# Weighing gathered expert rows one turn sooner in a woven two-block kernel

## The chip, the cores and the metric

The kernel runs on one core of a Trainium2 chip. The metric is device microseconds (us) of one execution; lower is better. The core has these engines: PE (matmuls; PEld is its weight load), DVE (vector), ACT (scalar), POOL (GpSimd) and SP (which here only issues the loads of weights). Each engine runs its own list of instructions in order and waits on semaphores; 16 DMA engines move data for all of them.

## The reference

Two transformer-like blocks follow each other on 512 positions of width 1024, in float32. The part of the first block that matters here is its last step, a mixture of 16384 small experts:

```
q         = h @ w_pq                       # 8 heads, two halves each
top 16 of 128 sub-scores per half, top 16 of the 16*16 sums per head   -> expert_idx, gates
act       = gelu(sum_d u[expert_idx] * h) * gates        # per position, head, pick
out       = sum over heads and picks of act * v[expert_idx]
```

So each position picks 8*16 = 128 experts, and for each of them one row of `u` (1024 numbers) and one row of `v` (1024 numbers) are fetched by index. The second block, on the 512 positions and 16 meta tokens, is a SwiGLU, a mixer (a retention with 4 heads and a sparse attention with 8 heads, merged by gates, with output products), a second SwiGLU and a norm. Its attention is causal, so its first half of positions can be computed before the first block has finished the second half.

## The kernel before, in words

**Weights.** All weights are cut into 682 slabs of 128 x 1024 floats (0.52 MB). SP loads each into one of 6 raw buffers (line 693). ACT rounds it (line 1479), DVE makes the remainder (line 2339), and PE multiplies in three products (high*high, high*low, low*high; line 735). A usual slab costs PE 24 matmuls of 256 or 272 columns, 8 steps of three; the third slab of each SwiGLU down product has 6 steps. The rounded slabs have a ring of READY = 4 places, so ACT may round slab t+3 only after the first matmul of slab t has ended (`act.wait_ge(slab_used, ...)`).

**Turns.** One slab of the second block is one turn t, counted from 0 in each half of the positions. BLOCK2 = 261 turns make a half: turns 0 to 43 are the up and gate products of the first SwiGLU, 44 to 67 its down product, 68 to 121 the index and retention part up to its last head, 122 to 152 gates, the retention's output product and attention values, 153 to 176 the attention heads, 177 to 192 the two output products of the mixer, 193 to 236 up and gate of the second SwiGLU, 237 to 260 its down product.

**The weave.** The gathers of the experts are cut into picks: one indirect DMA by POOL (line 3326) fetches, for 64 positions and two picks of each, 128 rows of `u` and `v` together, 128 x 2048 floats (1.05 MB). There are 512 picks, in 8 groups of 64. The first 256 run beside the rest of the first block. The last 256 (the second half of the positions) are woven into the turns of the second block's first half. They share SLOTS = 7 row buffers. For each pick the steps are: POOL gathers into a slot, once its last use is over (`uv_used`); DVE takes the dot product (`dot`, line 2646); ACT computes gelu, gate and a scaled diagonal (`coefficient`, lines 1793, 1798, 1805); PE weighs the `v` row by the diagonal into PSUM (`weigh`, line 1093), two picks at a time. Two picks in each run of three go to PE; the third is added by DVE (`add_row`, line 2802), on its own schedule `rows_by`. Where a group of 64 ends, PE and DVE add up and turn the sums (`add_sums`, line 2818; `turn_rows`, line 1106; `add_rows`), and the next group may not start on PE before the turn TURN + 3 (`held`).

**Who does what when.** The schedule is written into the order of each engine's instructions. `woven_by(t)` says how many picks are dotted by the end of turn t: t + 4 in the first SwiGLU, with one more for every fifth turn from turn 68 to 192. In its turn t, DVE makes the remainder of slab t+3 and then takes the dots up to `woven_by(t)`; ACT rounds slab t+3 and then does coefficients up to `woven_by(t - 1)`. PE, before slab t, weighs up to `added_by(t)`. Two places on PE weigh outside `slab()`: `fill()`, ahead of each attention head's scores, and `filled_norm`, which calls `fill(2)` and `fill(1)` around the first matmuls of a norm; both name how many turns behind they go.

**In-order neighbours.** In a SwiGLU's down product, DVE drains the PSUM bank of three slabs (line 2900) after its three turns; ACT squares the result (line 1878) before it goes on to the rounding and the coefficients of its next turn. In the mixer's last product the drain is line 3247, after two turns.

Of the kernel before, what the change touches and what calls it, by code (L numbers as in the profile page):

```python
# [186 lines left out]
BLOCK2 = 4 * FT + 2 * 3 * KT + 5 + 12 * RET_HEADS + 6 * KT + 3 * ATT_HEADS  # L187
# [15 lines left out]
def woven_by(t):  # L203

    if t < 0:
        return 0
    mixing = min(max(t + 1 - UP_AND_DOWN, 0), BLOCK2 - 2 * UP_AND_DOWN)
    return min(WOVEN, t + 4 + mixing // 5)


def turn_after(n):

    return next(t for t in range(BLOCK2) if woven_by(t - 3) >= n)


BOUNDS = [GROUP * (j + 1) for j in range(WOVEN // GROUP)]
TURN = [turn_after(n) for n in BOUNDS]
assert TURN[-1] + 4 < BLOCK2, TURN


def held(n, t):

    for bound, turn in zip(BOUNDS, TURN):
        if n > bound and t < turn + 3:
            return bound
    return n


def added_by(t, behind=3):

    return held(woven_by(t - behind), t)

# [115 lines left out]
def build(nc, slabs_d, xT_d, memT_d, metaT_d, vecs_d, consts_d, consts16_d, subk_d, wi_d, peer_uv_d, out_d,  # L348
          n_slabs):
    ctx = ExitStack()  # L350
    with ctx:
# [350 lines left out]
        def _(pe):  # L702
# [432 lines left out]
            def fill(behind=2):  # L1135


                if place[0] < BLOCK2:
                    weigh_to(added_by(place[0], behind))
# [9 lines left out]
            def slab():  # L1149

                t = place[0]
                place[0] += 1
                if t < BLOCK2:
                    weigh_to(added_by(t))
                    if t - 2 in TURN:
                        turn_rows(list(sums_at), acc.take())
                return Slab()
# [2331 lines left out]
```

## Time and profile before

| what | value |
|---|---|
| three timed runs | 3561.25, 3564.4, 3567.08 us (median 3564.4) |
| the profiled execution | 3561.25 us, of which the span of its instructions 3559.4 us |
| PE busy | 3168.9 us, 89% of the span |
| DVE busy | 2555.5 us, 72% |
| ACT busy | 1520.6 us, 43% |
| POOL busy | 808.9 us, 23% |
| DMA moved | 923.56 MB, mean 259 GB/s |
| mean granted PE clock | 0.965 of full speed |

A row of the table is the time in which that engine worked on anything; they overlap. The span runs from the first instruction to the last; 1.85 us of the profiled execution lie outside it. The woven turns 0 to 229 of the first half lie between about 1470 and 2580 us of the span.

### The profile page before, as it was taken

The numbers are of one execution on the slowest core, as the hardware profiler recorded it, in microseconds if no ns is written. First come the engines' busy times: TensorE is split into PE (matmuls) and PEld (weight loads), VectorE is DVE, ScalarE is ACT, GpSimd is POOL, SyncE is SP. The second block draws the span as 40 slices with busy tenths as digits, with TensorE's granted clock in tenths as the row PEclk, the third lists the DMA queues.
The fourth block names the chain that finished last, engine by engine and source line by source line (L and its number), as shares of the span: only waits on it lengthen the run. The fifth ranks groups of instructions, "written<-read, shape, count | busy, mean of one in ns | idle before, by whom it ended". The sixth has DMA issues, their size and how long they took to land.

```text
span 3559.4 us, 50298 instructions
## 1 busy us (share of the span) xinstructions
PE 3168.9 (89%) x18818; PEld 2492.1 (70%) x18818; DVE 2555.5 (72%) x4577; ACT 1520.6 (43%) x3103; POOL 808.9 (23%) x577
## 2 busy tenths in 40 slices
PE   7998889978787777799989998888999999999898
PEld 6886669844342111488766776666799988998898
DVE  6998243687776878688777777878867576768665
ACT  3222234245443333455444454545545443444443
POOL 1001236124444756233222232122200000000000
PEclk9999999989999999899899999989999999999999
DMA  3332224569999999699888999879956844453465
GB/s 124 95 94 77 71 83 143 180 257 416 409 418 411 417 401 415 268 417 416 334 341 327 339 389 399 309 282 361 373 180 186 269 138 131 134 182 106 143 188 155
DMA packets 185564, 923.56 MB, mean 259 GB/s; under 512 B 21776, under 2 KB 27152, under 8 KB 119520
## 3 DMA queue, kind: packets, MB, share of 16 engines
q0 software_dynamic: 73728, 536.90, 37.1%
q1 hardware_dynamic: 99248, 358.66, 30.2%
q10 hardware_dynamic: 12352, 24.87, 2.2%
q8 instruction: 146, 2.39, 0.3%
q14 instruction: 90, 0.74, 0.1%
HBM read 910.98 MB, written 9.37 MB: 259 GB/s over the span
## 4 chain that ended last, share of the span: by engine, by line
PE 59%; DVE 15%; DMA 13%; issue 5%; ACT 5%; POOL 3%; ACTq 0%; DVEq 0%; POOLq 0%; SPq 0%
PE psum L735 47%; DMA buffer_float<-in_peer_uv,buffer_uint 8%; PE psum L1093 5%; DMA raw_slabs<-in_slabs 4%; DVE buffer_float L2646 4%; POOL buffer_float L3326 2%; ACT slabs_rounded L1479 2%; DVE slabs_remainder L2339 2%; PE psum L1316 1%; DVE buffer_float L2802 1%; DVE buffer_float32r L2245 1%; DVE norm_recip_root L2253 1%; PE psum L1301 1%; DVE buffer_float L2299 1%; PE psum L1313 1%
## 5 line engine op out<-in xcount | busy, mean ns | idle before, releaser
L735 PE MATMUL psum<-buffer_float32r,slabs_rounded 128*128 128x256 f32 (+2 forms) x9568 | 1950.9, 303 | 79.1 <-POOL slabs_remainder L3311 30.1
L735 PEld LDWEIGHTS psum<-buffer_float32r,slabs_rounded 128*128 128x128 f32 x9568 | 1541.3, 192 | 233.3 <-issue 119.2
L735 PE MATMUL psum<-buffer_float32r,slabs_remainder 128*128 128x256 f32 (+2 forms) x4784 | 1437.9, 301 | 0.0
L2339 DVE TENSOR_TENSOR slabs_remainder<-raw_slabs,slabs_rounded 128x1024 fp32r<-128x1024 f32 x601 | 732.5, 1222 | 402.1 <-ACT slabs_rounded L1479 384.7
L1479 ACT ACTIVATE slabs_rounded<-raw_slabs 128x1024 fp32r<-128x1024 f32 x662 | 695.2, 1055 | 643.5 <-PE psum L735 469.3
L3326 POOL DMA_INDIRECT buffer_float<-in_peer_uv,buffer_uint x512 | 661.5, 1292 | 1253.4 <-PE psum L1093 710.2
L735 PEld LDWEIGHTS psum<-buffer_float32r,slabs_remainder 128*128 128x128 f32 x4784 | 916.6, 192 | 29.6
L1093 PE MATMUL psum<-buffer_float,buffer_float 128*64 128x512 f32 x1728 | 611.8, 624 | 208.0 <-ACT buffer_float L1805 188.0
L2646 DVE CUSTOM_DVE_ANT_0 buffer_float<-buffer_float,buffer_float 128x1024 f32<-128x1024 f32 x512 | 623.4, 1221 | 167.0 <-DMA buffer_float<-in_peer_uv,buffer_uint 164.2
L1093 PEld LDWEIGHTS psum<-buffer_float,buffer_float 128*64 128x64 f32 x1728 | 156.8, 140 | 564.5 <-issue 539.6
L1793 ACT ACTIVATE buffer_float<-buffer_float 128x1 f32<-128x1 f32 x512 | 100.7, 197 | 429.0 <-DVE buffer_float L2646 421.5
L3311 POOL TENSOR_TENSOR slabs_remainder<-raw_slabs,slabs_rounded 128x1024 fp32r<-128x1024 f32 x61 | 147.1, 2425 | 494.9 <-ACT slabs_rounded L1479 494.6
L735 PE MATMUL psum<-slabs_rounded,buffer_float32r 128*128 128x512 f32 (+1 forms) x608 | 182.0, 385 | 15.9 <-issue 15.9
L1805 ACT ACTIVATE buffer_float<-fixed,buffer_float 128x64 f32<-128x64 f32 x432 | 150.4, 348 | 40.4 <-ACT buffer_float L1798 0.7
L1463 ACT ACTIVATE buffer_float32r<-buffer_float 128x256 fp32r<-128x256 f32 (+3 forms) x224 | 104.0, 482 | 135.0 <-DVE buffer_float L2299 44.5
L2383 DVE SCALAR_TENSOR_TENSOR buffer_float<-buffer_float,vecs,buffer_float 128x512 f32<-128x512 f32 x232 | 158.8, 742 | 0.0
L1798 ACT ACTIVATE buffer_float<-buffer_float,buffer_float 128x1 f32<-128x1 f32 x512 | 150.9, 295 | 16.9
L735 PEld LDWEIGHTS psum<-slabs_rounded,buffer_float32r 128*128 128x128 f32 x608 | 112.1, 194 | 51.3 <-issue 30.2
L2245 DVE TENSOR_TENSOR buffer_float32r<-buffer_float,buffer_float32r 128x256 fp32r<-128x256 f32 (+2 forms) x224 | 123.9, 567 | 19.3 <-ACT buffer_float32r L1463 17.5
L735 PE MATMUL psum<-slabs_remainder,buffer_float32r 128*128 128x512 f32 (+1 forms) x304 | 115.0, 378 | 0.0
L2802 DVE SCALAR_TENSOR_TENSOR buffer_float<-buffer_float,buffer_float,buffer_float 128x1024 f32<-128x1024 f32 x76 | 97.3, 1281 | 0.0
L743 PE MATMUL psum<-buffer_float,raw_slabs 128*128 128x256 f32 x320 | 73.3, 385 | 0.7 <-DVE buffer_float L2299 0.7
(214 smaller groups left out, 2046.6 us busy)
## 6 DMA issues: line engine op xcount, KB each, us to landing
raw_slabs<-in_slabs SPq DMA_DIRECT2D x682, 512.0 KB
buffer_float<-in_peer_uv,buffer_uint POOLq DMA_INDIRECT x512
buffer_float<-kept ACTq DMA_DIRECT2D x4, 874.5 KB, 6.0
buffer_float<-rows ACTq DMA_DIRECT2D x12, 256.0 KB
xT<-in_xT ACTq DMA_DIRECT2D x4, 512.0 KB, 5.4
buffer_float<-in_consts ACTq DMA_DIRECT2D x8, 256.0 KB
kept<-buffer_float ACTq DMA_DIRECT2D x4, 512.0 KB
buffer_float<-kept ACTq DMA_DIRECT2D x2, 875.0 KB, 6.9
```

The source lines that it names most:

```text
L735: m = pe.matmul(out, a, b, start=start and j == 0, stop=stop and j == 2)
L1093: m = pe.matmul(psum[j * H64:(j + 1) * H64, b, :], diag[:, slot, :], uv_rows[slot][:, D + q * 512:D + (q + 1) * 512], start=first, stop=last)
L1479: act.activation(slab_h[:, j, :], raw[:, r, :], ACT.Copy).then_inc(slab_rounded, 1)
L1798: act.activation(coefs[:, slot:slot + 1], acts[:, slot:slot + 1], ACT.Copy, scale=gate)\
L1805: act.activation(diag[:, slot, :], stacked, ACT.Copy, scale=coefs[:, slot:slot + 1])\
L2245: dve.tensor_tensor(dst, src, high.bitcast(F32), ALU.subtract).then_inc(split, 1)
L2339: dve.tensor_tensor(slab_l[:, r, :], raw[:, r, :], slab_h[:, j, :].bitcast(F32), ALU.subtract)\
L2383: step(dve.scalar_tensor_tensor(out=acc, in0=cfp[:, h, t:t + S], scalar=w, in1=acc, op0=ALU.mult, op1=ALU.add))
L2646: dve.tensor_tensor_reduce(uv_rows[slot][:, 0:D], uv_rows[slot][:, 0:D], hrow[g], 1.0, 0.0, ALU.mult, ALU.add, dots[:, slot:slot + 1]).the ...
L2802: ins = dve.scalar_tensor_tensor(out=out_rows, in0=v, scalar=c, in1=out_rows, op0=ALU.mult, op1=ALU.add)
L3311: pool.tensor_tensor(slab_l[:, r, :], raw[:, r, :], slab_h[:, j, :].bitcast(F32), ALU.subtract)\
L3326: pool.indirect_dma_start(uv_rows[slot], None, peer_uv_d, bass.IndirectOffsetOnAxis(eidx[n // GROUP][:, n % GROUP:n % GROUP + 1], 0))\
```

## The change

It alters two numbers on PE's side: how many turns behind DVE's dots PE weighs (3 before, 2 after), and in the same way the turn in which a group of 64 is taken as complete, from which the adding up and the hold of the next group are placed.

```
 def turn_after(n):
-    return next(t for t in range(BLOCK2) if woven_by(t - 3) >= n)
+    return next(t for t in range(BLOCK2) if woven_by(t - 2) >= n)

-def added_by(t, behind=3):
+def added_by(t, behind=2):
     return held(woven_by(t - behind), t)
```

`TURN`, the turns in which the four woven groups end, goes from 63, 118, 171, 230 to 62, 117, 170, 229. `rows_by`, the dots of DVE and the coefficients of ACT keep their formulas. The explicit `fill(2)` and `fill(1)` keep theirs. No instruction is added or removed.

## Rows read from the trace of the kernel before

**Rows 1.** Busy us by stretch: length, PE, PEld, DVE, ACT, POOL, PE clock, DMA share, GB/s

```profile
1649.00:1745.00 96.00, 89.16 (x616) 76.30 (x616) 72.75 (x100) 44.75 (x100) 26.54 (x23) 0.96 0.97 385
...
2192.00:2360.00 168.00, 138.52 (x842) 109.07 (x840) 129.72 (x249) 90.46 (x197) 31.73 (x31) 0.90 0.80 299
...
2580.00:3400.00 820.00, 797.55 (x5961) 749.86 (x5958) 560.34 (x863) 379.75 (x537) 0.00 (x0) 0.99 0.53 164
```

**Rows 2.** The same view of four stretches inside the weave

```profile
1500.00:1710.00 210.00, 203.49 (x1459) 174.58 (x1459) 176.70 (x252) 106.94 (x245) 65.08 (x56) 1.00 1.02 417
2070.00:2160.00 90.00, 83.24 (x580) 69.00 (x577) 74.36 (x101) 44.26 (x99) 33.16 (x26) 0.98 1.02 417
2370.00:2430.00 60.00, 47.30 (x351) 39.49 (x349) 52.75 (x73) 28.14 (x68) 21.74 (x17) 0.99 1.01 414
2460.00:2560.00 100.00, 93.67 (x702) 79.92 (x702) 86.21 (x126) 51.52 (x122) 30.88 (x27) 1.00 1.02 417
```

**Rows 3.** Waits of PE, 1480 to 2600 us: waiter, releaser, us, times, longest

```profile
PE psum L1093 <- ACT buffer_float L1805: 22.0, 15, 3.1
...
PE psum L1363 <- DVEq L3156: 14.6, 6, 6.4
```

**Rows 4.** Waits of ACT, 1487 to 1649 us

```profile
ACT slabs_rounded L1479 <- DMA raw_slabs<-in_slabs: 61.9, 36, 3.7
```

**Rows 5.** Waits of DVE, 2050 to 2192 us

```profile
DVE buffer_float L2646 <- DMA buffer_float<-in_peer_uv,buffer_uint: 17.5, 15, 2.5
```

**Rows 6.** Timeline of ACT and PE, first SwiGLU: start, us, instruction, idle before

```profile
1514.75 0.35 ACT L1805 ACTIVATE buffer_float<-fixed,buffer_float 128x64 f32<-128x64 f32 x1
...
1515.02 0.39 PE L735 MATMUL psum<-buffer_float32r,slabs_rounded 128*128 128x272 f32 x1 [0.59 <-DVE buffer_float L2886]
...
1518.22 0.65 PE L1093 MATMUL psum<-buffer_float,buffer_float 128*64 128x512 f32 x2
```

**Rows 7.** Timeline of PE, its down product, turns 54 to 58

```profile
1688.75 1.94 PE L1093 MATMUL psum<-buffer_float,buffer_float 128*64 128x512 f32 x8 [0.83 <-ACT buffer_float L1805]
...
1690.98 0.29 PE L735 MATMUL psum<-buffer_float32r,slabs_remainder 128*128 128x272 f32 x1
...
1691.36 0.29 PE L735 MATMUL psum<-buffer_float32r,slabs_remainder 128*128 128x272 f32 x1
...
1700.03 1.94 PE L1093 MATMUL psum<-buffer_float,buffer_float 128*64 128x512 f32 x8 [0.87 <-ACT buffer_float L1805]
```

**Rows 8.** Timeline of ACT and DVE between those two weighings

```profile
1692.60 1.06 ACT L1479 ACTIVATE slabs_rounded<-raw_slabs 128x1024 fp32r<-128x1024 f32 x1 [1.89 <-DMA raw_slabs<-in_slabs]
...
1693.69 1.23 DVE L2339 TENSOR_TENSOR slabs_remainder<-raw_slabs,slabs_rounded 128x1024 fp32r<-128x1024 f32 x1 [1.27 <-ACT slabs_rounded L1479]
...
1694.83 1.22 DVE L2646 CUSTOM_DVE_ANT_0 buffer_float<-buffer_float,buffer_float 128x1024 f32<-128x1024 f32 x1
...
1695.98 1.28 DVE L2802 SCALAR_TENSOR_TENSOR buffer_float<-buffer_float,buffer_float,buffer_float 128x1024 f32<-128x1024 f32 x1
1697.18 0.43 DVE L2900 SCALAR_TENSOR_TENSOR xT<-psum,xT 128x272 f32<-128x272 f32 x1
...
1697.98 1.04 ACT L1479 ACTIVATE slabs_rounded<-raw_slabs 128x1024 fp32r<-128x1024 f32 x1
```

**Rows 9.** Timeline, turn 66: a rounding that waited for PE alone

```profile
1739.04 0.52 PE L735 MATMUL psum<-buffer_float32r,slabs_rounded 128*128 128x272 f32 x2
...
1739.53 1.06 ACT L1479 ACTIVATE slabs_rounded<-raw_slabs 128x1024 fp32r<-128x1024 f32 x1 [3.70 <-PE psum L735]
```

**Rows 10.** Timeline of PE where the first woven group ends

```profile
1729.15 3.65 PE L1106 MATMUL psum<-fixed,buffer_float 128*128 128x64 f32 x16 [3.01 <-DVE buffer_float L2818]
```

**Rows 11.** Timeline behind the mixer's last slab (turn 192)

```profile
2423.21 1.04 ACT L1479 ACTIVATE slabs_rounded<-raw_slabs 128x1024 fp32r<-128x1024 f32 x1
...
2423.45 1.94 PE L1093 MATMUL psum<-buffer_float,buffer_float 128*64 128x512 f32 x8 [1.98 <-ACT buffer_float L1805]
...
2428.19 0.69 DVE L3247 SCALAR_TENSOR_TENSOR xT<-psum,xT 128x512 f32<-128x512 f32 x1
```

## The prediction

> **What bounds the kernel now.** I read the page first (PE busy 89% of the span), then the busy time by stretch. After the weave PE is busy 797.55 us of 820 at a clock of 0.99 [rows 1]: a microsecond by which PE leaves the weave later is a microsecond at the end. So only what happens to PE between 1470 and 2580 us counts. There, long stretches (460 us of them in rows 2) have the DMA engines at a share of 1.01 to 1.02, moving 414 to 417 GB/s. A turn of the first SwiGLU asks for one slab and one pick, 0.52 + 1.05 = 1.57 MB by the code; at 417 GB/s that is 3.77 us, 11.3 us for three turns. PE's own work for three turns is 24 steps of 0.38 us (two successive steps start at 1690.98 and 1691.36 [rows 7]), 9.1 us, and one pair weighed, 1.94 us: 11.0 us, or 10.4 in a down product, where one slab in three has 6 steps. DVE is busy 176.70 of 210 us [rows 2]. So three things are nearly full, DMA a little more than the others, and what joins them is a chain: a slab lands, ACT rounds it, DVE makes its remainder and only then the next dot, ACT only after its next rounding does the diagonal, PE weighs. ACT stands 61.9 us in 36 waits for slabs to land in the first SwiGLU [rows 4]; the waits of PE say what is left of the lead: already three turns behind, PE waits 15 times for a diagonal, 22.0 us in all [rows 3].
>
> (The Trainium skill, DMA: Bandwidth & Descriptors, section "Where 436 GB/s comes from", puts the ceiling of the 16 engines at 435 GB/s. The trace never shows more than 417 in these stretches; by the page's figure three turns would take 10.8 us, below PE's 11.0, and DMA would not be the bound at all in the up and gate products. The measured rate is used.)
>
> **The change part by part.** Nothing is added or removed. By the schedule's functions 88 pairs are woven; 84 are weighed exactly one slab sooner, 4 (three ahead of heads' scores, one in the second norm) stay, because a `fill` did them two turns behind before. The four group ends move one turn up. Weighing costs PE the same 1.94 us wherever it stands; the question is if the diagonal is there, and what PE no longer does while it waits. What is queued behind the waiting weigh on PE is the next slab, and behind the first matmul of that slab wait ACT's next rounding (ring of 4) and SP's next load (ring of 6), so a wait of PE comes back to the chain that it waits for.
>
> *Up and gate products* (turns 2 to 43, 193 to 229; 27 pairs). For the pair weighed at 1518.22 the diagonal is done at 1514.75 + 0.35 = 1515.10 [rows 6]. One slab sooner PE would stand at 1514.43 (1515.02 less its wait of 0.59), and there it waits anyway until 1515.02 for DVE to empty a bank. So an odd pair costs 0.1 us. Even pairs have no such wait, and their diagonals come about a microsecond late. But these stretches run at the pace of DMA; once PE is that microsecond later, the landings are early by as much. I take +1 us for each SwiGLU, +2 (0 to 6).
>
> *Down product of the first SwiGLU* (turns 44 to 67). Here the step is largest. Now: a pair is weighed at 1688.75 and the next at 1700.03, 11.28 us [rows 7], the pace of DMA. The chain that sets the second is seen whole: rounding at 1692.60, which had waited 1.89 us for the slab to land; remainder 1693.69; dot 1694.83; `add_row` 1695.98; the drain of the bank 1697.18; a square; rounding 1697.98 [rows 8]; diagonal; weigh at 1700.03. That is 7.43 us from rounding to weigh with no gap. The rounding is that of turn 55, and the weigh stands before slab 58; slabs 55, 56 and 57 run meanwhile. After, it stands before slab 57. From the end W of one weighing: slab 54 takes 8 x 0.38 = 3.0 us, slab 55 starts, its first matmul lets ACT round 0.49 us later (1739.04 to 1739.53, where nothing else held it [rows 9]), and 7.43 us on PE may weigh: W + 10.9, with slabs 55 and 56 done at W + 8.4. With the weighing itself (1.9) the cycle is 12.8 us for 11.28: the loop through all four engines is now the bound, and DMA no longer. Six pairs (turns 46 to 61) go through it: five cycles of +1.5 are 7.5, and coming in PE loses between nothing and one slab (3.0 us); as the pairs here are weighed the moment their diagonal is there, I take 2.5. Going out some is given back: at the group's end PE now stands 3.01 us for DVE's sums and then turns them [rows 10]; with the end one turn sooner and DMA ahead, that wait goes, and some of the slowness around it. I take 10 - 4 = +6 (3 to 10).
>
> *Retention and its output product* (turns 68 to 152). In the heads PE is mostly the bound and the diagonals are early; nothing or 2 us. In the output product (2070 to 2160) DMA is at 1.02 again [rows 2], and pairs that are weighed the moment their diagonal comes now cost PE a slab of lead once: up to 3.0. +3 together (0 to 8).
>
> *Attention* (1 us in 6 is idle on PE: 138.52 busy of 168 [rows 1]). PE waits 14.6 us in 6 waits for the rotated heads [rows 3]. Most pairs that leave a `fill` now stand before the gate slab of the same head, behind the query and key slabs, so they cover the same wait. Two stand on a late diagonal: +2 (-1 to 6).
>
> *The mixer's output products and the norm.* Behind slab 192 PE weighs a pair at 2423.45, after a wait of 1.98 us for its diagonal; the rounding of turn 192 is at 2423.21 and the last drain at 2428.19, 5.0 us later [rows 11]. So slab 192 ended at 2421.5 and began at 2418.5. One slab sooner, the same diagonal holds slab 192 until 2423.4 + 1.9 = 2425.3; its rounding can't be before 2425.8; the drain comes at 2430.8, 2.6 us later, and the norm with it. With what the turns before lose, +3 (0 to 6).
>
> *What it gives.* A slot is free one slab (3.0 us) sooner wherever the diagonal was early, and after a hold. DVE waits 17.5 us for gathers between 2050 and 2192 [rows 5], right behind the second group's end; gathers started 3 us earlier, while DMA still has room, take something off each of three ends. -4 (-8 to 0).
>
> **Sum.** 2 + 6 + 3 + 2 + 3 - 4 = +12 us. The profiled execution took 3561.25 us (span 3559.4 and 1.85 around it), so 3573; it was the fastest of three, and the median is 3564.4, so 3576 on the median. The bounds of the terms taken together give 0 + 3 + 0 - 1 + 0 - 8 = -6 and 6 + 10 + 8 + 6 + 6 = +36; they won't all fall one way.
>
> **Rivals.**
> (a) *Hidden*: DMA is the bound of the stretches, so PE's stalls are only moved, and the down product's loop is shorter than I make it because the drain no longer waits behind `add_row`. For it: 417 GB/s everywhere in rows 2. Against: the gapless 7.43 us. From the sum, the 6 of the down product shrinks to 1 and the norm's 3 to 0: +4, 3568.
> (b) *Faster*: the row slots are what DMA waits for. With gathers a slab earlier DMA keeps busy in the stretches where it now has room (share 0.80 in the attention, 0.97 in the down product [rows 1]), and the full stretches behind start with that much done, up to one gather each (1.05 MB at 417 GB/s, 2.5 us). Four group ends and four entries into full stretches: 8 x 2.5 = 20 less the forecast's 16 of losses scaled to a half, -12, 3552. It decides if DVE's waits for gathers, not PE's for diagonals, set the pace; 22.0 against 17.5 us of waits leave that open, but the second are on DVE, which has room (74.36 of 90 us busy there [rows 2]).
> (c) *Much slower*: every one of some 45 pairs in full stretches pays as those of the down product, +1.5 less nothing: 45 x 1.5 = 68, half of it hidden by DMA: about +34, 3598. A share of it could be the clock: longer stands of PE let it fall from 2.4 to 1.2 GHz. Against that, between 2370 and 2430 PE stands 12.7 us of 60 and the granted clock is 0.99 [rows 2]; where PE stood longer at a time, in the attention, it is 0.90 [rows 1]. (The Trainium skill, TensorE: Matmul & The Clock Gate, section "HAM oscillation", says that idle gaps between groups of matmuls throttle the array again; it would add to this rival, and the rows of the full stretches do not bear it out for gaps of this size.)
>
> **How the numbers follow.** About 7 us (0.2%) is what a measurement here can tell from no change. Forecast (+7 to +26): 0.50. (a) 0.22, within 0.2%. (b) 0.16, faster. (c) 0.12, slower. So faster 0.16, same 0.22, slower 0.62. The range 3560 to 3594 leaves out (c) and most of (b).
>
> **What would show it.** In the trace after: PE's waits for L1805 up from 22 us and 15 times to 50 us or more and over 40 times; the distance of weighings between 1650 and 1715 us at 12.8 and no longer 11.3 us; in that stretch ACT's roundings released by PE (L735) and no longer by a landing, and DMA below 1.0; slab 192's drain 2 to 3 us later against the slab before; 2580 to the end unchanged in length. It is wrong if the distance of the weighings stays 11.3, or if the waits for gathers (L2646) vanish and the weave ends earlier.

## The result and the profile after

| | before | after |
|---|---|---|
| median of the timed runs | 3565.7 us (4 runs, 3561.25 to 3567.54) | 3620.5 us (4 runs, 3614.74 to 3626.57) |
| ratio after to before | | 1.0155, 95% interval 1.0136 to 1.0175 |
| the profiled execution: span | 3559.4 us | 3623.2 us |
| PE busy, same 18818 matmuls | 3168.9 us | 3195.1 us |

The change costs 55 us. The forecast was 3576, +12, with a range up to 3594: the direction held, the size did not. Below, a ratio is turned into us with 3566 us; each label's ratio is against runs of the kernel before on the same chip.

Busy time by stretch, after; the columns are those of rows 1, and the stretches answer to rows 1 and 2 with the delay that they have by then. The last row is the down product, turns 44 to about 59, where the kernel before has a share of 1.02 and 416 GB/s in the same 64 us (its row follows in the second fence):

```profile
1507.00:1650.00 143.00, 135.53 (x975) 117.13 (x975) 119.16 (x174) 72.68 (x169) 43.26 (x37) 1.00 1.00 400
...
1649.00:1745.00 96.00, 81.24 (x548) 66.55 (x546) 63.37 (x86) 38.64 (x87) 24.29 (x22) 0.95 0.94 350
...
2517.00:2617.00 100.00, 88.88 (x648) 74.68 (x648) 82.24 (x121) 50.04 (x116) 29.14 (x25) 0.98 1.00 406
...
1649.00:1713.00 64.00, 53.38 (x363) 44.38 (x361) 42.99 (x58) 26.02 (x59) 15.69 (x15) 0.95 0.93 353
```

```profile
1649.00:1713.00 64.00, 60.17 (x432) 51.33 (x430) 51.25 (x70) 31.59 (x70) 19.52 (x17) 1.00 1.02 416
```

The up and gate stretches have 400 and 406 GB/s where rows 2 have 417. Next the waits, after: PE from 1480 to 2660 us (answers to rows 3), ACT from 1487 to 1654 (rows 4), DVE from 2082 to 2240 (rows 5), and ACT in the down product, 1660 to 1713:

```profile
PE psum L1093 <- ACT buffer_float L1805: 95.7, 45, 14.3
PE psum L1363 <- DVEq L3156: 13.5, 6, 6.2
PE psum L1093 <- DVE xT L2653: 8.5, 3, 5.2
...
ACT slabs_rounded L1479 <- DMA raw_slabs<-in_slabs: 41.8, 21, 4.7
ACT slabs_rounded L1479 <- PE psum L735: 24.3, 13, 3.5
...
DVE buffer_float L2646 <- DMA buffer_float<-in_peer_uv,buffer_uint: 2.2, 4, 1.4
...
ACT slabs_rounded L1479 <- PE psum L735: 19.5, 8, 4.2
```

PE waits 45 times and 95.7 us for diagonals, where it waited 15 times and 22.0 us [rows 3]. The waits for transfers shrink (ACT's 61.9 to 41.8, DVE's for gathers 17.5 to 2.2): what the engines waited for has moved from DMA to each other. The last row had no wait for a landing in the same place; before, from 1655 to 1713 us, it had nine, and a single short wait for PE:

```profile
ACT slabs_rounded L1479 <- DMA raw_slabs<-in_slabs: 10.0, 9, 2.3
...
ACT slabs_rounded L1479 <- PE psum L735: 0.6, 1, 0.6
```

The down product after, PE's weighings alone (answers to rows 7; start, duration, wait before), then, from turn 62 on, the group's end (answers to rows 10) and the first weighings of the next group:

```profile
1660.23 3.56 PE L1093 MATMUL psum<-buffer_float,buffer_float 128*64 128x512 f32 x8 [2.90 <-ACT buffer_float L1805]
...
1674.68 1.94 PE L1093 MATMUL psum<-buffer_float,buffer_float 128*64 128x512 f32 x8 [2.35 <-ACT buffer_float L1805]
...
1687.46 3.60 PE L1093 MATMUL psum<-buffer_float,buffer_float 128*64 128x512 f32 x8 [2.37 <-ACT buffer_float L1805]
...
1701.94 1.94 PE L1093 MATMUL psum<-buffer_float,buffer_float 128*64 128x512 f32 x8 [2.36 <-ACT buffer_float L1805]
...
1714.73 3.62 PE L1093 MATMUL psum<-buffer_float,buffer_float 128*64 128x512 f32 x8 [2.38 <-ACT buffer_float L1805]
...
1744.60 1.89 PE L1106 MATMUL psum<-fixed,buffer_float 128*128 128x64 f32 x16
...
1755.00 1.97 PE L1093 MATMUL psum<-buffer_float,buffer_float 128*64 128x512 f32 x4 [5.18 <-DVE xT L2653]
```

The distances are 14.45, 12.78, 14.48 and 12.79 us where they were 11.3. 12.8 is the forecast's number. The other 1.7 us are the weighing itself: every second one takes 3.6 us instead of 1.94. The granted clock says why: 0.53 in the stretch of the weighing at 1687, 1.00 at 1702, 0.54 at 1715:

```profile
1687.40:1691.00 3.60, 3.54 (x9) 0.87 (x9) 1.45 (x3) 0.00 (x0) 0.00 (x0) 0.53 1.03 427
...
1701.90:1705.50 3.60, 3.56 (x21) 2.27 (x22) 1.54 (x4) 1.18 (x3) 0.85 (x1) 1.00 1.02 421
...
1714.60:1718.30 3.70, 3.57 (x9) 0.90 (x9) 1.52 (x3) 0.00 (x0) 0.00 (x0) 0.54 1.03 420
```

That is the lower of TensorE's two levels, 1.2 GHz. Over the whole kernel the weighing group grows from 611.8 us to 634.8 for the same 1728 matmuls, 23.0 of the 26.2 us that PE is busier. (The Trainium skill, TensorE: Matmul & The Clock Gate, section "HAM oscillation", describes this pattern of idle gap and slow next group; here the trace agrees for the stands before 1660.23, 1687.46 and 1714.73, and not for the like ones of 2.35 and 2.36 us before 1674.68 and 1701.94.)

At the group's end the 3.01 us wait of rows 10 is gone and the turning takes 1.89 us instead of 3.65. But in the middle of the next group's first weighing, at 1755.00, PE now stands 5.18 us for a bank that DVE's `add_rows` (line 2653) empties; in the kernel before that group's first two weighings there, at 1737.15 and 1744.56, had no wait.

The third place is the end of the last retention head. First before, then after: ACT's rounding (line 1479) that stands behind `act.wait_ge(kept_ret, ...)`, a wait for the writes of that head's keys and values to memory.

```profile
2054.21 1.06 ACT L1479 ACTIVATE slabs_rounded<-raw_slabs 128x1024 fp32r<-128x1024 f32 x1 [2.53 <-DMA kept<-buffer_float]
```

```profile
2096.70 1.06 ACT L1479 ACTIVATE slabs_rounded<-raw_slabs 128x1024 fp32r<-128x1024 f32 x1 [12.74 <-DMA kept<-buffer_float]
...
2109.42 3.68 PE L1093 MATMUL psum<-buffer_float,buffer_float 128*64 128x512 f32 x8 [14.25 <-ACT buffer_float L1805]
```

Before, the write is issued at 2050.59 us; by busy time, the 4.6 us ahead of it and then the stretch in which it is under way:

```profile
2046.00:2050.60 4.60, 4.60 (x22) 3.03 (x22) 2.82 (x5) 1.67 (x5) 0.00 (x0) 1.00 0.14 56
2050.60:2054.20 3.60, 3.60 (x23) 2.22 (x24) 0.00 (x0) 1.07 (x2) 0.94 (x1) 1.00 0.71 246
```

After, it is issued at 2082.88; the stretch in which it is under way:

```profile
2083.00:2096.50 13.50, 12.16 (x88) 10.41 (x84) 0.00 (x0) 0.95 (x2) 1.87 (x2) 1.00 1.01 395
```

Before, the write met DMA engines that had been nearly idle (0.14) and were busy 0.71 of the time while it ran; after, they are full (1.01). That the held-back gathers of the next group made the room is the explanation that e12 tests. ACT stands, DVE has no rounding to work on (busy 0.00 of 13.5 us), and PE then waits 14.25 us for its diagonal.

And the mixer's last turns (answers to rows 11): the last two drains, and the weighing between them; before, the drains are at 2420.06 and 2428.19 us.

```profile
2468.84 0.68 DVE L3247 SCALAR_TENSOR_TENSOR xT<-psum,xT 128x512 f32<-128x512 f32 x1
...
2472.23 3.46 PE L1093 MATMUL psum<-buffer_float,buffer_float 128*64 128x512 f32 x8 [3.25 <-ACT buffer_float L1805]
...
2480.76 0.68 DVE L3247 SCALAR_TENSOR_TENSOR xT<-psum,xT 128x512 f32<-128x512 f32 x1
```

How much longer four stretches became, from the first product of the one slab to that of the other, in the profiled executions (us against before; the labels are those of the next section):

| turns (before) | after | e1 | e2 | e4 | e7 | e12 | e17 |
|---|---|---|---|---|---|---|---|
| 44 to 64 (74.2) | +17.9 | +2.1 | +14.5 | +20.1 | +1.0 | +15.6 | +1.1 |
| 121 to 125 (18.2) | +13.6 | +9.2 | +2.5 | +4.9 | +5.0 | +5.7 | +3.2 |
| 165 to 171 (34.0) | +9.7 | +11.4 | +1.3 | +9.6 | +10.8 | +10.1 | +6.3 |
| 181 to 185 (19.1) | +8.5 | +8.4 | +2.3 | +8.6 | +8.6 | +8.9 | +5.3 |

Between them some comes back (turns 129 to 165 give 11.4 us back in after), so the table shows places, and the ratios below show prices. A single trace is not exact either. Up to turn 43, after and e4 have the same instructions, and yet their turns 0 to 43 are 3.3 and 7.8 us longer than before's. And before's own 18.2 us for turns 121 to 125 are at the short end: e2, e5 to e8 and e10, which change neither these turns nor the group ends, have 0.7 to 5.2 us more there. So the write's part of after's 13.6 us is 8 to 13, an estimate from these rows.

### The profile page after: what moved, and what is told of

The parts are those of the page before. It is cut to its first block, busy times and chain, and to the rows that moved or that the text cites. A ratio compares the mean times of both kernels' runs of the same rounds, so it can differ in the third digit from the quotient of the medians.

```text
span 3623.2 us, 50298 instructions
## 1 busy us (share of the span) xinstructions
PE 3195.1 (88%) x18818; PEld 2506.2 (69%) x18818; DVE 2557.0 (71%) x4577; ACT 1520.6 (42%) x3103; POOL 798.5 (22%) x577
## 4 chain that ended last, share of the span: by engine, by line
PE 60%; DMA 13%; DVE 13%; ACT 6%; issue 5%; POOL 3%; ACTq 0%; DVEq 0%; POOLq 0%
PE psum L735 47%; DMA buffer_float<-in_peer_uv,buffer_uint 7%; PE psum L1093 7%; DMA raw_slabs<-in_slabs 5%; DVE buffer_float L2646 3%; ACT slabs_rounded L1479 2%; POOL buffer_float L3326 2%; DVE slabs_remainder L2339 1%; PE psum L1316 1%; DVE buffer_float32r L2245 1%; DVE norm_recip_root L2253 1%; ACT buffer_float L1805 1%; PE psum L1301 1%; ACT buffer_float L1798 1%; DVE buffer_float L2802 1%
## 5 line engine op out<-in xcount | busy, mean ns | idle before, releaser
L3326 POOL DMA_INDIRECT buffer_float<-in_peer_uv,buffer_uint x512 | 651.0, 1272 | 1321.2 <-PE psum L1093 610.0
L1093 PE MATMUL psum<-buffer_float,buffer_float 128*64 128x512 f32 x1728 | 634.8, 647 | 268.7 <-ACT buffer_float L1805 254.7
L1093 PEld LDWEIGHTS psum<-buffer_float,buffer_float 128*64 128x64 f32 x1728 | 164.6, 143 | 632.1 <-issue 610.5
L1898 ACT ACTIVATE buffer_float<-psum 128x256 f32<-128x256 f32 (+1 forms) x88 | 33.9, 385 | 98.0 <-PE psum L735 98.0
## 6 DMA issues: line engine op xcount, KB each, us to landing
buffer_float<-in_peer_uv,buffer_uint POOLq DMA_INDIRECT x512, 11.6
buffer_float<-rows ACTq DMA_DIRECT2D x12, 256.0 KB, 10.1
```

Source lines behind the costliest of these rows:

```text
L1093: m = pe.matmul(psum[j * H64:(j + 1) * H64, b, :], diag[:, slot, :], uv_rows[slot][:, D + q * 512:D + (q + 1) * 512], start=first, stop=last)
L3326: pool.indirect_dma_start(uv_rows[slot], None, peer_uv_d, bass.IndirectOffsetOnAxis(eidx[n // GROUP][:, n % GROUP:n % GROUP + 1], 0))\
```

## The experiments

| label | what | ratio, 95% interval | us |
|---|---|---|---|
| after | both edits | 1.0155, 1.0136 to 1.0175 | +55 |
| e1 | after, three behind in the down product | 1.0091, 1.0065 to 1.0118 | +32 |
| e2 | before, two behind in the down product alone | 1.0068, 1.0042 to 1.0093 | +24 |
| e3 | before, group ends a turn earlier alone | 1.0006, 0.9994 to 1.0018 | +2 |
| e4 | before, two behind everywhere, group ends as they were | 1.0148, 1.0122 to 1.0173 | +53 |
| e5 | e2, PE's stands filled | 1.0021, 1.0011 to 1.0032 | +7 |
| e6 | e2, DVE's row sums a turn later | 1.0024, 1.0011 to 1.0036 | +9 |
| e7 | before, two behind in turns 153 to 192 | 1.0034, 1.0021 to 1.0047 | +12 |
| e8 | before, four behind in the down product | 0.9995, 0.9985 to 1.0006 | -2 |
| e9 | before, two behind in turns 68 to 152 | 0.9999, 0.9988 to 1.0010 | 0 |
| e10 | before, two behind in the up and gate products | 1.0034, 1.0022 to 1.0046 | +12 |
| e11 | four behind everywhere, group ends a turn later | 1.0116, 1.0100 to 1.0132 | +41 |
| e12 | after, second hold a turn longer | 1.0110, 1.0094 to 1.0127 | +39 |
| e13 | e7, nine stands filled | 1.0081, 1.0066 to 1.0095 | +29 |
| e14 | before, stands at norms and group ends filled | 1.0040, 1.0027 to 1.0053 | +14 |
| e15 | before, stands at norms filled | 0.9999, 0.9989 to 1.0008 | 0 |
| e16 | after, stands filled as in e5, e13 and e14 | 1.0140, 1.0122 to 1.0158 | +50 |
| e17 | e7, five stands filled | 1.0025, 1.0015 to 1.0034 | +9 |
| e18 | e1 and e12 together | 1.0067, 1.0054 to 1.0081 | +24 |

**Which of the two edits, and is it the down product?** The theory is that of the prediction: a loop through four engines, now with the clock's fall on top. The rival is that delays are only moved.

e1:

```
-def added_by(t, behind=2):
-    return held(woven_by(t - behind), t)
+DOWN = range(2 * FT, TURN[0])
+def added_by(t, behind=None):
+    return held(woven_by(t - (behind or (3 if t in DOWN else 2))), t)
```

> The change, but in turns 44 to 61 (down product of the first SwiGLU) PE weighs three turns behind as before. Loop theory: the distances of the weighings there go back from 12.8 and 14.5 us to 11.3 us, and the 19 us that this stretch costs in the trace of after are saved, so about 3601 us, a ratio to before near 1.010. Rival (the lag is only moved): PE loses the same time in the turns behind, against DMA or at the group's end, and the ratio stays near 1.0155.

e2 has the mirror of it in the kernel before (`2 if t in DOWN else 3`, and `DOWN` to `TURN[0] - 1`).

> The kernel before, but in turns 44 to 61 alone PE weighs two turns behind. Loop theory as sized in the prediction: cycles of 12.8 us, +6 us in all (ratio 1.002). Loop theory with the clock: every other weighing falls to half clock (3.6 us for 1.94) and nothing is given back at the group's end, +15 to +19 us (ratio 1.004 to 1.0055). Rival (moved only): within 2 us of before.

e3 and e4 each take one of the two lines of the diff.

> The kernel before with the group ends one turn up (62, 117, 170, 229), PE weighing three turns behind. If the group ends are what sends gathers into the writes of kept keys at the fourth retention head, ACT waits over 10 us for them here too and the time is some 10 us over before (1.003). If it is the sooner weighing, the wait stays near 2.5 us and the time is within 3 us of before. The last pair of a group is weighed one turn behind the end then, so up to 3 us may be lost at each of four ends.

> The kernel before with PE weighing two turns behind, the group ends where they were (63, 118, 171, 230). If the group ends cause the collision with the writes of kept keys, this saves some 13 us of the 55: ratio near 1.012. If the sooner weighing does, it stays near 1.0155.

The group ends alone cost nothing that can be measured; the weighing makes nearly all of it. e3's trace came out between its two expectations, though: ACT does wait for the write of the kept keys, 7.7 us, and the time is still within 3 us.

```profile
2065.83 1.06 ACT L1479 ACTIVATE slabs_rounded<-raw_slabs 128x1024 fp32r<-128x1024 f32 x1 [7.75 <-DMA kept<-buffer_float]
```

The down product costs 24 us alone and 23 taken out of the changed kernel: a cost of its own, not moved to it or hidden by the rest.

**What makes up the down product's 24 us?** e5 keeps PE busy in the stand (products of constants into a bank that is free):

```
                     if len(waiting) == 2:
+                        if place[0] - 1 in DOWN:
+                            b = gm.banks[gm.n % 3]
+                            pe.wait_ge(bank_free[b], gm.uses[b] + 1)
+                            for _ in range(5):
+                                pe.matmul(psum[:, b, 0:256], ident, fixed[:, P:P + 256], start=True, stop=True)
                         weigh(*waiting)
```

> As e2 (down product two turns behind, all else as before), and in front of the wait for the diagonal of those six weighings PE does five 128x256 products of constants into a bank of gm that is free (extra work, its result unused), about 2.1 us, so that it does not stand. If the clock theory holds (every second weighing of e2 took 3.6 us for 1.94 because PE had stood 2.4 us), the granted clock stays at 1.00 there, all distances become 12.8 us instead of 12.8 and 14.5, and of the 20 us of e2 about 5 go: 3581, ratio 1.0045. If the slow weighings have another cause (a busy port, the data), the distances stay 12.8 and 14.5 and the time that of e2 or more.

e6 takes one instruction out of the loop:

```
 def rows_by(t):
-    return held(woven_by(t - 2), t)
+    return held(woven_by(t - (3 if t in DOWN else 2)), t)
```

> As e2, but DVE's own row sums (add_row, 1.28 us) of the down product come one turn later, so that they lie no longer between the dot and the drain of the bank on the chain. If the chain through four engines sets the stall, it is about 1.2 us shorter: PE's waits for the diagonals of these pairs fall from 2.4 to about 1.2 us, the distances go to 11.5 to 11.8 us, no weighing is at half clock, and the time is about 3571 (ratio 1.002). If instead the stall is that of late landings or gathers, nothing changes against e2 (1.0068) or it gets worse, as the slots are held a turn longer.

PE's weighings, e2, then e5, then e6 (their inserted lines move 1093 to 1096, and 1805 to 1808 or 1813; line 1139 is the filling):

```profile
1666.53 1.94 PE L1096 MATMUL psum<-buffer_float,buffer_float 128*64 128x512 f32 x8 [2.37 <-ACT buffer_float L1808]
...
1679.32 3.63 PE L1096 MATMUL psum<-buffer_float,buffer_float 128*64 128x512 f32 x8 [2.38 <-ACT buffer_float L1808]
...
1693.84 1.94 PE L1096 MATMUL psum<-buffer_float,buffer_float 128*64 128x512 f32 x8 [2.35 <-ACT buffer_float L1808]
```

```profile
1666.25 2.32 PE L1139 MATMUL psum<-fixed 128*128 128x256 f32 x10
1668.79 1.94 PE L1096 MATMUL psum<-buffer_float,buffer_float 128*64 128x512 f32 x8 [0.22 <-ACT buffer_float L1813]
...
1681.59 1.94 PE L1096 MATMUL psum<-buffer_float,buffer_float 128*64 128x512 f32 x8 [0.23 <-ACT buffer_float L1813]
```

```profile
1668.13 1.94 PE L1096 MATMUL psum<-buffer_float,buffer_float 128*64 128x512 f32 x8 [1.18 <-ACT buffer_float L1808]
...
1679.73 1.94 PE L1096 MATMUL psum<-buffer_float,buffer_float 128*64 128x512 f32 x8 [1.18 <-ACT buffer_float L1808]
...
1703.63 1.94 PE L1096 MATMUL psum<-buffer_float,buffer_float 128*64 128x512 f32 x8 [1.51 <-ACT buffer_float L1808]
...
1715.94 3.46 PE L1096 MATMUL psum<-buffer_float,buffer_float 128*64 128x512 f32 x8 [1.90 <-ACT buffer_float L1808]
```

e2 repeats the pattern of after in a kernel that is otherwise the old one: distances 12.79 and 14.52. In e5 four of the five are 12.8 (one is 14.2, with 1.65 us of stand left), no weighing is slow, and the clock of the stretch is 1.00. Its ratio fell further than forecast, to 1.0021 for 1.0045; the traces give the clock less (turns 44 to 64 grow 12.8 us in e5 and 14.5 in e2, whose two slow weighings are 3.4 us together), and the intervals of e2 and e5 are 4 us from each other. e2 has only four runs, 3578.18 to 3595.95 us, and its trace is of the fastest. So the clock's fall has a part in this stage's price that is shown, and whose size lies between the traces' 2 us and the medians' 17. In e6 the two waits behind the first pair are 1.18 us, as forecast, and the distances 11.6; later ones are 1.51 (11.9 and 12.0), and the last, 1.90, is followed by a slow weighing, which the forecast had ruled out. Turns 44 to 64 grow 7.9 us. The chain is confirmed by its length: 1.2 us less on it, 1.2 us less of distance at first.

**The other stages, each alone.** The kernel before with `behind` at 2 in `SOONER`:

```
+SOONER = range(153, 193)            # e7; e9: range(68, 153); e10: turns 0 to 43 and from 193
+def added_by(t, behind=None):
+    return held(woven_by(t - (behind or (2 if t in SOONER else 3))), t)
```

> Kernel before, behind=2 only in turns 153 to 192 (attention and the mixer's output products), group ends as before. In the profile of the changed kernel slab starts slipped by 9.7 us at turns 165 to 171 and 8.5 us at 181 to 185 and won 14 us back between. Theory 1 (weighings at late diagonals before whole slabs, PE standing over 4 us, then half clock): both slips appear here too, net +10 to +13 at turn 193, median about 3576 (1.003). Theory 2 (they come from the group ends or from the delay brought in from ahead): not here, 3566 (1.000).

> Kernel before, behind=2 only in turns 68 to 152 (retention heads and their output product), group ends as before. Theory 1 (each stage's own late diagonals): the profiles of after and of weighing-only put little there: e4 moves by +1.3 us between turns 68 and 153, so the median is 3566 to 3569 (1.0000 to 1.0010). Theory 2 (the stage has a loop of its own that the earlier delay merely hides, as PE comes later anyway): +5 to +10, 3571 to 3576.

> Kernel before, behind=2 only in the first 44 turns and from turn 193 on (the up and gate products of both SwiGLUs). The profile of weighing-only slipped by 7.8 us in the first and 7.7 in the second, where the forecast took +1 each: expected 3577 to 3581 (1.003 to 1.0045) if it is each stage's own; 3567 if the slips were carried in from elsewhere.

Each as its first theory had it, by the ratio. The four parts add up to 0.0068 + 0.0034 - 0.0001 + 0.0034 = 0.0135 against e4's 0.0148, within the intervals. In e7 PE waits 32.9 us in 11 waits for diagonals from 2200 to 2470 us, where before has 12.4 us in 6. In e10 the price shows as a rate: DMA's share stays near 1, but it moves less.

```profile
1500.00:1650.00 150.00, 139.38 (x991) 119.36 (x991) 123.22 (x179) 74.52 (x175) 38.87 (x36) 0.99 1.00 397
2470.00:2570.00 100.00, 87.84 (x644) 74.09 (x642) 79.30 (x118) 48.21 (x113) 27.39 (x24) 0.97 0.98 392
```

Against the 417 GB/s of rows 2, 397 over 150 us and 392 over 100 us are 7.2 and 6.0 us of transfers not made, together near the 12 us measured.

**The mirror.** e8 is e2 with 4 for 2; e11 is the change turned round (`behind=4`, `t - 4` in `turn_after`).

> Kernel before, but four turns behind instead of three in the down product of the first SwiGLU alone (turns 44 to 61). The mirror of e2. If lead against the diagonals is what that stage wants, the waits there (before: all six pairs weighed the moment their diagonal came) vanish and the stage goes at the pace of DMA or PE: 0 to -4 us, about 3563 (0.9993). If the slots (seven) are the limit at that lead, gathers come late and it is slower: up to 3575.

> The change mirrored: weighing four turns behind and the group ends a turn later. If the lead against the diagonals were still short at three (PE waits 22 us for diagonals before), up to 20 us come off and more after the end of each late pair: 3550 to 3560. If the seven slots are the limit at that lead (a pair holds its slots 3 us longer, gathers start later), the waits of DVE for gathers take its place: 3566 to 3585. I hold the second the likelier for the whole.

Three turns is the middle. With four in the down product the stage is where it was, at 411 GB/s and a share of 1.01; the waits for diagonals that were to vanish there stay (3.2 us in 4, before 3.8 us in 4). With four everywhere the time is above what either expectation had (3608 us for at most 3585). PE's waits for diagonals fall (12.9 us in 8), and DVE's for gathers rise from 19.0 us in 16 waits to this, 1480 to 2600 us of e11:

```profile
DVE buffer_float L2646 <- DMA buffer_float<-in_peer_uv,buffer_uint: 88.2, 60, 6.4
```

**The write of the kept keys.** e12 holds the second group back one turn more in the changed kernel; e18 has that and e1's edit.

```
-        if n > bound and t < turn + 3:
+        if n > bound and t < turn + 3 + (bound == 2 * GROUP):
```

> The changed kernel, with the hold of the second group (no weighing or row sum of the next group) one turn longer, so that the gathers behind it start a turn later and leave the DMA engines to the write of the kept keys and values. If the collision of that write with the gathers costs what the profile shows (ACT waits 12.7 us for it where it waited 2.5 before, and slabs slip 13.6 us between turns 121 and 125), ACT's wait falls to about 2.5 us, the slip to about 4, and the median by 4 to 8 us, to 3612 to 3616 (ratio 1.013 to 1.0145). If the wait only hides others, 3620 as after.

> The changed kernel, but three turns behind in the down product (as e1) and the second group's hold one turn longer (as e12). If both costs are separate: 1.0155 - 0.0064 - 0.0045 = 1.0046, 3582 us. If one hides the other: 1.007 to 1.009, 3591 to 3598.

In e12 the wait of 12.7 us is gone (ACT waits for no write there) and 16 us with it, 3 more than the profile's 13.6 and twice what was forecast. e18 came out between its two theories, nearer the second, whose 1.007 lies in its interval: from e1 the longer hold takes 9 us, not 16, and as the intervals of e1 and e18 overlap, the 9 are not clear of noise. The wait grows with what else is changed: 2.5 us before, 7.7 with the earlier group ends alone (e3, +2 us), 9.1 in e1, 12.7 in after, and none in e4. So the earlier group ends bring the wait about, and its price goes from nothing measurable in e3 to 16 us in after. One thing stays open: e4 has no such wait and yet costs 53 us. Either the earlier group ends give about as much as the collision takes, as e12 (39 us) against e4 suggests, or e4 loses elsewhere; no run separates these, and by the turns above single traces differ by as much as 4 us where nothing differs.

**Filling stands elsewhere.** e13 puts the filling of e5 into nine weighings of e7, e17 into five of them (4 to 10 products each). e14 and e15 do it in the kernel before, at the norms and (e14) ahead of `turn_rows`; e16 has in the changed kernel the filling of the down product, seven of e13's nine and those of e14.

> As e7 (two turns behind in turns 153 to 192 alone), and in front of nine of its weighings whose diagonal comes 2 to 6 us late PE does 4 to 10 products of constants (128x256) into a free bank, so that it does not stand. If the half clock behind the stands is a good part of the loss (ratio of e7 1.0034, some 12 us), the slips at turns 165 to 171 (+10.8) and 181 to 185 (+8.6) shrink by 2 to 3 us each and the ratio falls to about 1.0020; if the loss is the stand alone, the ratio stays at 1.0034 and only the granted clock of the stretch rises.

> As e7, with fillings only at the weighings of turns 166, 169, 182, 184 and 192, where a bank of gm is free. In e13 the slip at turns 181 to 185 was 5.4 us with fillings and 8.6 in e7 without. If the half clock is a share of the loss: slips at 165 to 171 of 7 to 9 us instead of 10.8, at 181 to 185 of 5.4 instead of 8.6, ratio 1.0015 to 1.0025 against e7's 1.0034. If the stand alone counts at the end: 1.0034.

> Kernel before (three behind), with products of constants in PE's stands at the norms (3 ahead of the mean squares, 3 ahead of the spread, 4 ahead of the first product) and 6 ahead of each turning of sums at the four group ends. Before, the clock is 0.50 from 1749 to 1773 us behind stands of 0.9, 1.6 and 1.6 us, and from 1729 to 1735 behind one of 3.0 us: about 15 us of PE's time at half clock that could be 15 less 7. If PE sets the pace there, -8 to -12 us, 3555 to 3558 (ratio 0.997 to 0.998). If DMA, DVE or ACT set it, 3566 (1.000).

> As e14 without the fillings at the group ends. If the 24 us at half clock behind the norm at 1749 us are the larger part, 3557 to 3560 (ratio 0.998); else 3566.

> The changed kernel, with the stands filled in the down product (as e5), at seven weighings of turns 164 to 192 (as e13), at the norms and at the group ends (as e14). If the clock's falls make 15 to 20 us of the change's 55 as well as what before loses at its norms, 3595 to 3605 (ratio 1.008 to 1.011); if stages hide them, 3612 or more (1.013).

e13 failed as a test: its fillings waited themselves for a bank that DVE had not emptied, 9.8 us in 2 waits. e17 keeps those where the bank is free: the stretches shrink to +6.3 and +5.3 (from +10.8 and +8.6), the first by more than the forecast 7 to 9, the second as forecast, and the clock between turns 181 and 185 goes from 0.90 to 1.00. The ratio of 1.0025 lies below e7's, with intervals that overlap, so at the end this is likely and not shown. e14 was slower, likely for the reason of e13 (6.2 us in one wait of the filling). e16's gain of 5 us over after is inside the intervals; in its down product all five distances are 12.8 and no weighing is slow, and the stage is 3 us shorter than in after (+14.8 for +17.9). e15 refuted its theory. The filling did its work, and the clock fell 12 us later all the same (e15, by stretch; PE busy 7.76 of 8 us, then 3.11 of 4 us in products of 128 columns, each pair 0.21 us late for DVE's operands, then half clock for 12 us):

```profile
1750.00:1758.00 8.00, 7.76 (x42) 5.96 (x38) 4.77 (x17) 4.34 (x11) 2.81 (x4) 1.00 0.94 349
1758.00:1762.00 4.00, 3.11 (x17) 2.49 (x17) 3.48 (x9) 1.82 (x5) 0.00 (x0) 0.92 1.00 423
1762.00:1774.00 12.00, 12.00 (x55) 11.16 (x56) 9.82 (x15) 5.69 (x9) 1.14 (x1) 0.50 0.81 293
```

No run beats the kernel before; e3, e8, e9 and e15 can't be told from it.

## Why the prediction was wrong

**The step that failed** is the term of the down product, "I take 10 - 4 = +6 (3 to 10)"; alone it measures +24 (e2, 15 to 33). The loop was right: the weigh stands in it, the cycle is 12.8 us where the weighing runs at full clock, ACT's roundings are released by PE, DMA falls below 1.0. Two things were wrong.

1. *The clock.* It was put into a rival and argued away by a stretch with 12.7 us of standing at 0.99 [rows 2]. That row is a sum over 60 us. The stands that the change makes come one before each weighing, 2.4 us each, and in after every second one is followed by 3.6 us for 1.94. The forecast had the length of the stand in its own numbers (12.8 less 10.4 of work) and did not ask what the clock does after it. Its own rows 10 showed it: the turning behind the stand of 3.01 us took 3.65 us, at half clock (row below), where it takes 1.89 in after with no stand. e5, with the stands filled, has no slow weighing and costs 7 us for 24. How much of that is the clock stays open (2 to 17 us, above).
2. *"Going out some is given back"*, -4. The wait of 3.01 us did vanish, and the next weighings met one of 5.18 us for a bank. e3, the group ends alone, gains nothing. In e2's trace the 10 are 14.5 by turn 64, and 2.7 more are lost to turn 68 instead of 4 given back. With that e2's profiled execution is 17 us longer than before's; its median is +24, with an interval that starts at 15.

```profile
1729.00:1733.00 4.00, 3.85 (x18) 3.88 (x19) 2.16 (x2) 1.45 (x3) 0.00 (x0) 0.50 1.01 414
```

The other terms follow. Alone, the four parts make 48 of the 55 us; the other 7 are the group ends and what the parts do to each other, near the noise of these sums.

**Up and gate products**, "+1 us for each SwiGLU, +2 (0 to 6)": measured +12 (e10). "Once PE is that microsecond later, the landings are early by as much" is the sentence that failed. ACT's waits for landings did shrink in after's first SwiGLU (61.9 to 41.8 us), but its waits for PE grew from 8.4 to 24.3 (42.3 and 23.7 in e10), and in e10 DMA moved 397 and 392 GB/s instead of 417. The likely reason is that the slots and rings that the transfers wait for are freed by the same late engines; no run tests that by itself.

**Retention and its output product**, +3 (0 to 8): by itself 0 (e9), at the kind end of the range. But with earlier group ends it holds the collision with the write of the kept keys, 16 us by e12 and 9 by e18. The prediction asked what earlier gathers would run into only for DMA's room ("while DMA still has room"), not for ACT's wait for a small write; the row with 2.53 us was in the trace of before.

**Attention, and the mixer's output products with the norm**, +2 and +3: together +12 (e7). The place and mechanism held. Behind turn 192 the last two drains are 11.92 us apart where they were 8.13: +3.8 for a forecast 2.6, and the weighing's 3.46 instead of 1.94 is more than the difference. The stands before other turns of the output products, 4.66 and 4.06 us, had no term. Filling took 3.3 us off the 8.6 of turns 181 to 185 (e17).

**What it gives**, -4: DVE's waits for gathers went from 17.5 to 2.2 us as that line supposed, and no part run alone got faster by it (e3, e9, e7, e10). Rival (b) falls by that: its condition came about, its gain did not. Rival (a) falls by e1 and e2. Rival (c), 3598 and at 0.12, came nearest, with the clock as its part; it too was 22 us short, and its premise, that every pair pays alike, did not hold (nothing in e9).

**The signs announced**: over 40 waits and 50 us or more (45 and 95.7), distances of 12.8 (half of them), ACT released by PE (8 of 8), DMA below 1.0 (0.93): seen. "Slab 192's drain 2 to 3 us later" was 3.8. From turn 235 to 521 the profiled execution was 4.9 us longer, where "unchanged" was forecast; e4, with the same weighing, has 0.4 there and e9, which costs nothing, 5.3, so this is the spread of single executions.

## What to carry to other kernels

When a change makes an engine stand at a regular place, price the stand and what runs behind it: look in the trace for the granted clock right behind single stands of that length, not at the mean of a long stretch. Before crediting a later stage with catching up, name whose resource would be ahead; where slots and rings are freed by the delayed engines, as here, do not count on it. And before moving transfers earlier, list the small waited-for writes of that moment, since the idle DMA time that they had may be what made them cheap.

## What the runs showed of the hardware

Two stands of the same length before the same work can differ: 2.37 us before 1687.46 was followed by a weighing at clock 0.53, 2.36 us before 1701.94 by one at 1.00. In e6, stands of 1.18 and 1.51 us were followed by weighings of 1.94 us, and one of 1.90 us by one of 3.46. Longer is not always worse: in e2 a stand of 2.83 us at 1653.73 was followed by 1.94, in e3 one of 2.27 at 1677.96 by 3.62. In e15 the clock went to 0.50 with no stand over 0.21 us, behind products that each waited a little for their operands. (The Trainium skill, TensorE: Matmul & The Clock Gate, section "A second HAM failure mode: psum-queue depth-cycling", tells of many small idle moments that make the clock oscillate; the trace of e15 shows the small waits and the fall.)
